# Hybrid decoder layer: two head groups normalised and transposed ahead of the last stick values

### Which function is being tuned?

```python
def group_rms(o, eps=1e-6):
    of = o.reshape(B, S, -1).astype(jnp.float32)
    return (of * lax.rsqrt(jnp.mean(of * of, -1, keepdims=True) + eps)).astype(o.dtype)

def hybrid_mixer(h, ...):
    o_a = banded_window_attention(...)                 # 8 heads x 64 = 512 features
    o_b = g[..., 0:1] * o_cmp + g[..., 1:2] * o_slc + g[..., 2:3] * o_win   # 512 features
    o_c = stick_breaking_attention(...)                # 16 heads x 64 = 1024 features
    merged = jnp.concatenate([group_rms(o_a), group_rms(o_b), group_rms(o_c)], axis=-1) * mix_gain
    return merged @ w_out                              # 2048 x 2048

def reference(x, c, ...):
    h = layer_norm(x) * (1.0 + sc1) + sh1
    y = hybrid_mixer(h, ...)
    x = layer_norm(alpha * x + (1.0 + g1) * y, ln1_g[l], ln1_b[l])
    h = layer_norm(x) * (1.0 + sc2) + sh2
    y = hierarchical_moe(h, ...)                       # 32 experts, top 2 of one group
    x = layer_norm(alpha * x + (1.0 + g2) * y, ln2_g[l], ln2_b[l])
    return x
```

### What does the change do?

Groups A and B get their square sums, power and multiplication while the third stick step is still being prepared. Their eight feature blocks are transposed (16 transposes, banks 5, 6, 7 and 4) between the row sums and the last two stick steps, and ScalarE copies all of them. Group C's squares are taken in three parts, as its stick values come, into `csq`, and a reduction adds the parts. The output projection begins with block 1 of slices 0 and 1 (`AHEAD` = 3 slices in all), then the 16 transposes of group C through banks 0 to 3, then block 1 of slice 2, then block 0 of slices 0 to 2; from slice 3 on the order is as before. The ring slots of slices 0 to 2 come free in block 0's products.

```diff
--- before.py
+++ after.py
@@ -170,7 +170,7 @@
             + do("turn", 5) + w(1) + do("values", 5) + do("z", 0) + w(1) + do("suffix", 0) + w(1)
             + do("sticks", 0) + do("z", 1) + w(1) + do("suffix", 1) + w(1) + do("sticks", 1)
             + do("z", 2) + do("z", 3) + w(1) + do("suffix", 2) + w(1) + do("suffix", 3) + w(1)
-            + do("row", 4) + do("sticks", 2) + do("sticks", 3) + do("columns", 4)),
+            + do("row", 4) + do("turn_ab", 0) + do("sticks", 2) + do("sticks", 3) + do("columns", 4)),
         (5, [("wout", k, 0) for k in range(KC)]),
     ]
     assert next(rest, None) is None
@@ -191,6 +191,8 @@
 N_SMALL = 11
 
 SUM_BANKS = (2, 3, 4, 5, 2, 3, 4, 5)
+AB_BANKS = (5, 6, 7, 4)
+AHEAD = 3
 X1T_BANKS = ((0, 1, 2, 3), (2, 3, 2, 3))
 MOE_STEPS, MOE_FLUSH_STEPS, MOE_START_STEPS = 1, 12, 3
 MOE_PASS_STEPS = MOE_FLUSH_STEPS + MOE_START_STEPS
@@ -329,6 +331,7 @@
         vblk = sb("vblk", [P, 2, 256])
         cst = sb("cst", [P, 4, TB * HB])
         ssq = sb("ssq", [P, TB, 3])
+        csq = sb("csq", [P, TB, 3])
         minus_half = sb("minus_half", [P, TB * 3])
         lg = sb("lg", [P, TB, NG + NE])
         r1 = sb("r1", [P, 10, TB])
@@ -377,8 +380,8 @@
                              "o_full"))
         z_done, l_done, sp_done, zr_done, clamp_done, a_done, oc_full = (
             sem(n) for n in ("z_done", "l_done", "sp_done", "zr_done", "clamp_done", "a_done", "oc_full"))
-        sq_done, merged_ready, mT_full, mT_even, mT_odd = (
-            sem(n) for n in ("sq_done", "merged_ready", "mT_full", "mT_even", "mT_odd"))
+        sq_done, merged_ready, ab_turned, ab_copied, c_turned, c_even, c_odd = (
+            sem(n) for n in ("sq_done", "merged_ready", "ab_turned", "ab_copied", "c_turned", "c_even", "c_odd"))
         y_full, nb_ready, xn2_ready, route_mm, rtab_ready, rank_full, route_ready = (
             sem(n) for n in ("y_full", "nb_ready", "xn2_ready", "route_mm", "rtab_ready",
                              "rank_full", "route_ready"))
@@ -638,10 +641,12 @@
                 st.wait()
             assert st.n == POOL_STICK, st.n
 
-            norms[0] += 1
-            pool.wait_ge(var_ready, norms[0])
-            flat = ssq[:].rearrange("p c g -> p (c g)")
-            g.tensor_tensor(flat, flat, minus_half[:], ALU.pow).then_inc(rstd_ready, 1)
+            for lo, hi in ((0, 2), (2, 3)):
+                norms[0] += 1
+                pool.wait_ge(var_ready, norms[0])
+                part = ssq[:, :, lo:hi]
+                power = minus_half[:, 0:TB * (hi - lo)].rearrange("p (c g) -> p c g", c=TB)
+                g.tensor_tensor(part, part, power, ALU.pow).then_inc(rstd_ready, 1)
             for c in (0, 0, 1, 1):
                 rsqrt_variance(c)
 
@@ -763,16 +768,33 @@
                     act.wait_ge(o_full, b)
                 sc.copy(ptw, psf[:, 0:3 * BN]).then_inc(pt_taken, 1)
 
-            def squares(blocks, groups):
-
-                for blk in blocks:
-                    for gi in groups:
-                        lo, hi = ((0, 512), (512, 1024), (1024, 2048))[gi]
-                        if squared[0]:
-                            act.wait_ge(sq_done, squared[0])
-                        sc.activation(ptw[:, 0:hi - lo], merged[:, blk, lo:hi], ACT.Square,
-                                      accum_out=ssq[:, blk, gi:gi + 1]).then_inc(sq_done, 1)
-                        squared[0] += 1
+            def square(src, total):
+
+                if squared[0]:
+                    act.wait_ge(sq_done, squared[0])
+                sc.activation(ptw[:, 0:src.shape[1]], src, ACT.Square, accum_out=total).then_inc(sq_done, 1)
+                squared[0] += 1
+
+            def squares_ab():
+
+                for blk in range(TB):
+                    for gi in (0, 1):
+                        square(merged[:, blk, gi * 512:(gi + 1) * 512], ssq[:, blk, gi:gi + 1])
+
+            def squares_c(part):
+
+                first, last = ((0, 1), (2, 2), (3, 3))[part]
+                act.wait_ge(small_taken, small_turn("sticks", last, 0) + 1)
+                for blk in range(TB):
+                    square(merged[:, blk, 1024 + first * 256:1024 + (last + 1) * 256], csq[:, blk, part:part + 1])
+
+            def take_turned_ab():
+
+                for b in range(4):
+                    act.wait_ge(ab_turned, b + 1)
+                    for k in (2 * b, 2 * b + 1):
+                        sc.mul(featT[:, k, :], ps[:, AB_BANKS[b], (k % 2) * SEQ:(k % 2 + 1) * SEQ],
+                               gaincol[:, k:k + 1]).then_inc(ab_copied, 1)
 
             squared = [0]
 
@@ -832,16 +854,20 @@
                     act.dma_start(rowg, ln1_g[0:1, :].partition_broadcast(P)).then_inc(ln_in, 16)
                     act.dma_start(rowb, ln1_b[0:1, :].partition_broadcast(P)).then_inc(ln_in, 16)
                 if (kind, a) == ("z", 1):
-                    squares(range(TB), (0, 1))
-            act.wait_ge(small_taken, len(small_uses))
-            squares(range(TB), (2,))
-            for b in range(1, 8, 2):
-                act.wait_ge(mT_full, b + 1)
-                for k in (2 * b, 2 * b + 1):
+                    squares_ab()
+                elif (kind, a) == ("suffix", 3):
+                    squares_c(0)
+                elif kind == "turn_ab":
+                    take_turned_ab()
+                elif kind == "sticks" and a > 1:
+                    squares_c(a - 1)
+            for b in (1, 3):
+                act.wait_ge(c_turned, b + 1)
+                for k in (8 + 2 * b, 9 + 2 * b):
                     sc.mul(featT[:, k, :], ps[:, b, (k % 2) * SEQ:(k % 2 + 1) * SEQ],
-                           gaincol[:, k:k + 1]).then_inc(mT_odd, 1)
-
-            act.wait_ge(mT_full, 8)
+                           gaincol[:, k:k + 1]).then_inc(c_odd, 1)
+
+            act.wait_ge(c_turned, 4)
             act.dma_start(tokens[:], x.rearrange("(c p) d -> p c d", p=P)).then_inc(xr_in, 16)
 
             def take_turned_rows(c, n):
@@ -1209,6 +1235,14 @@
                     last = mm(ps[:, bank, 256 + i * HD:256 + (i + 1) * HD], s[:, 1024 + at * P:1024 + (at + 1) * P],
                               value[:, 1, v0:v0 + HD], start=False, stop=True)
                 last.then_inc(oc_full, 1)
+
+            def turn_merged(t, bank):
+
+                for k in (2 * t, 2 * t + 1):
+                    for c in range(TB):
+                        last = pe.transpose(ps[:, bank, (k % 2) * SEQ + c * P:(k % 2) * SEQ + (c + 1) * P],
+                                            merged[:, c, k * P:(k + 1) * P], ident[:])
+                return last
 
             pe.wait_ge(xnT_copied, 8)
             for kind, a, b in SCHEDULE[:FIRST_WOUT]:
@@ -1273,18 +1307,14 @@
                     suffix_sums(a)
                 elif kind == "sticks":
                     stick_values(a)
-
-
-            pe.wait_ge(merged_ready, 6)
-            pe.wait_ge(ada_taken, 2)
-            for b in range(8):
-                for k in (2 * b, 2 * b + 1):
-                    for c in range(TB):
-                        last = pe.transpose(ps[:, b, (k % 2) * SEQ + c * P:(k % 2) * SEQ + (c + 1) * P],
-                                            merged[:, c, k * P:(k + 1) * P], ident[:])
-                last.then_inc(mT_full, 1)
-            pe.wait_ge(mT_even, KC // 2)
-            pe.wait_ge(mT_odd, KC // 2)
+                elif kind == "turn_ab":
+                    pe.wait_ge(merged_ready, 4)
+                    pe.wait_ge(clamp_done, 4)
+                    for t in range(4):
+                        if AB_BANKS[t] == 4:
+                            pe.wait_ge(proj_taken, 2 * len(WIN_GROUPS))
+                        turn_merged(t, AB_BANKS[t]).then_inc(ab_turned, 1)
+
 
             def out_product(c, j, k):
                 n = index_of("wout", k, 0)
@@ -1309,7 +1339,23 @@
                               start=k == 0, stop=k == KC - 1)
                 return last
 
-            for k in range(KC - HELD):
+            pe.wait_ge(ab_copied, 8)
+            for k in range(AHEAD):
+                arrived(pe, index_of("wout", k, 0))
+                if k == AHEAD - 1:
+                    pe.wait_ge(merged_ready, 6)
+                    pe.wait_ge(ada_taken, 2)
+                    for t in range(4):
+                        turn_merged(4 + t, t).then_inc(c_turned, 1)
+                for j in range(4):
+                    out_product(1, j, k)
+            pe.wait_ge(c_even, 4)
+            pe.wait_ge(c_odd, 4)
+            for k in range(AHEAD):
+                for j in range(4):
+                    last = out_product(0, j, k)
+                last.then_inc(pe_freed, 1)
+            for k in range(AHEAD, KC - HELD):
                 arrived(pe, index_of("wout", k, 0))
                 for c in range(TB):
                     for j in range(4):
@@ -1767,29 +1813,39 @@
                     dve.wait_ge(zr_done, a + 1)
```

(40 more changed lines are left out.)

### What does the profiler show before the change?

The page is one execution under the profiler, slowest core; times in us unless marked ns, Lnnn a source line. Parts: engine busy times, 40 slices in busy tenths (PEclk is TensorE's granted clock), DMA queues, the critical chain, the costliest instruction groups (busy, mean ns, idle before and its releaser), DMA issues.

```text
span 1548.5 us, 17830 instructions
## 1 busy us (share of the span) xinstructions
PE 1466.5 (95%) x6955; PEld 777.6 (50%) x6959; DVE 567.5 (37%) x864; ACT 158.6 (10%) x296; POOL 71.1 (5%) x84
## 2 busy tenths in 40 slices
PE   5899999999989999999999999999999999999994
PEld 3678886788554464444444444434434434434331
DVE  4663657666762272222222222222212212222246
ACT  1001201133310030000000000000000000000000
POOL 6900000000000010000000000000000000000000
PEclk9999999999989989999999999999999999999997
DMA  9999779669757658999999999999999999999993
GB/s 393 414 401 393 297 292 383 245 255 384 305 215 282 271 211 357 377 414 421 422 422 422 422 421 422 421 422 421 423 421 423 422 422 422 421 422 422 421 422 135
DMA packets 81306, 576.10 MB, mean 372 GB/s; under 512 B 10226, under 2 KB 10610, under 8 KB 11378
## 3 DMA queue, kind: packets, MB, share of 16 engines
q1 hardware_dynamic: 78480, 568.36, 89.5%
q10 hardware_dynamic: 2788, 7.21, 1.2%
HBM read 573.18 MB, written 2.10 MB: 372 GB/s over the span
## 4 chain that ended last, share of the span: by engine, by line
PE 77%; DMA 14%; DVE 3%; ACT 1%; issue 0%; SPq 0%; POOL 0%; DVEq 0%; POOLq 0%
PE ps L1401 24%; DMA ring<-in_w_down 14%; PE ps L984 11%; PE ps L1427 8%; PE ps L1375 8%; PE ps L1291 7%; PE ps L1366 6%; PE ps L1010 4%; PE ps L1130 1%; PE ps L1108 1%; PE ps L1003 1%; PE ps L1185 1%; DMA ring<-in_w_mod 1%; PE ps L1119 1%; PE ps L993 0%
## 5 line engine op out<-in xcount | busy, mean ns | idle before, releaser
L1401 PE MATMUL ps<-ring,keyval 128*64 128x512 f32 x1384 | 383.6, 594 | 0.0
L1401 PEld LDWEIGHTS ps<-ring,keyval 128*64 128x64 f32 x1384 | 120.1, 137 | 200.7 <-issue 197.0
L984 PE MATMUL ps<-featT,ring 128*128 128x256 f32 x928 | 215.6, 387 | 5.3 <-DVE featT L1524 3.5
L2003 DVE TENSOR_SCALAR keyval<-ps,cols 128x128 f32<-128x128 f32 x256 | 87.4, 404 | 295.1 <-PE ps L1375 295.1
L1427 PE MATMUL ps<-ring,work 128*64 128x512 f32 x640 | 173.6, 600 | 22.8 <-DMA ring<-in_w_down 22.8
L984 PEld LDWEIGHTS ps<-featT,ring 128*128 128x128 f32 x928 | 177.7, 195 | 30.9 <-issue 4.7
L1982 DVE TENSOR_TENSOR featT<-featT,ps 128x512 f32<-128x512 f32 x112 | 75.6, 685 | 208.8 <-PE ps L1366 208.8
L1375 PEld LDWEIGHTS ps<-work,queryT 128*128 128x128 f32 x1024 | 122.8, 192 | 37.4 <-issue 37.4
L1375 PE MATMUL ps<-work,queryT 128*128 128x128 f32 x1024 | 126.3, 277 | 2.0 <-DVE work L1991 2.0
L1366 PE MATMUL ps<-keyval,work 128*128 128x512 f32 x240 | 120.0, 612 | 0.0
L1401 PE MATMUL ps<-bias,keyval 128*64 128x512 f32 x264 | 116.9, 595 | 0.0
(11 more groups left out here) (301 smaller groups left out, 1245.0 us busy)
## 6 DMA issues: line engine op xcount, KB each, us to landing
ring<-in_w_gate SPq DMA_DIRECT2D x92, 1024.0 KB, 20.8
ring<-in_w_up SPq DMA_DIRECT2D x81, 1024.0 KB, 21.3
ring<-in_w_down SPq DMA_DIRECT2D x80, 1024.0 KB, 19.2
ring<-in_w_ada SPq DMA_DIRECT2D x64, 1024.0 KB, 7.5
ring<-in_w_in SPq DMA_DIRECT2D x40, 1024.0 KB, 9.5
ring<-in_w_mod SPq DMA_DIRECT2D x32, 1024.0 KB, 13.6
bias<-in_w_down SPq DMA_DIRECT2D x31, 1024.0 KB, 18.5
g1b<-in_w_up SPq DMA_DIRECT2D x30, 1024.0 KB, 22.9
```

The source lines that it names most:

```text
L984: return mm(ps[:, b, half * SEQ:(half + 1) * SEQ], lhsT, featT[:, k, :], start=first and half == 0, stop=final, skip_group_check=True)
L1401: last = mm(ps[e * WIN:(e + 1) * WIN, m, :], x_pair[:, k, e * WIN:(e + 1) * WIN], slots[pair_slot(j + e, first)][:, kk * BN:(kk + 1) * BN] ...
L2003: ins = dve.tensor_scalar(x_pair[:, k, :], ps[:, 6 + b % 2, (k % 4) * P:(k % 4 + 1) * P], cols[:, 3, k:k + 1], cols[:, 2, k:k + 1], ALU.mu ...
```

### How long did it take before?

| what | value |
|---|---|
| median of 3 runs | 1551.25 us (1550.51 to 1553.72) |
| the profiled execution | 1550.21 us, span 1548.5 us |
| TensorE (PE) busy | 1466.5 us, 95% of the span |
| VectorE (DVE) busy | 567.5 us, 37% |
| ScalarE (ACT) busy | 158.6 us, 10% |
| GpSimd (POOL) busy | 71.1 us, 5% |
| read from HBM | 573.18 MB, 372 GB/s over the span |
| chain that ended last | PE 77%, DMA 14%, DVE 3%, ACT 1% |

### Did it help?

Faster: a run takes 0.62% less time than it did.

| kernel | median us | range | runs |
|---|---|---|---|
| before | 1553.72 | 1550.51 to 1558.04 | 5 |
| changed | 1542.51 | 1541.59 to 1544.42 | 5 |

The ratio is 0.9938, with a 95% interval of 0.9919 to 0.9958: 9.6 us faster, between 6.5 and 12.6 us, so the gain is clear of the noise though it is under 1%. (The two medians alone are 11.2 us apart.) The profiled executions took 1550.21 and 1542.09 us.

The account below looks back on a forecast made before the run. The prediction took TensorE to be bound by a serial tail before the output products. Idle time filled, 7.3 us, and clock kept, 2.3 us, were summed to 9.5 us, less about 1 us: 1542.6 us, range 1540.3 to 1547.0.

Parts of the forecast that it names:

- the expert stage starting earlier with it: After the output products: expert loads are released by TensorE's progress, so the expert stage starts earlier and little gain is lost.
- wait term: At the head of the output projection: 7.3 us of TensorE's idle time filled with transposes and products.
- clock term: At the transposes behind the 6.3 us gap, where the granted clock was 0.54: 2.3 us of clock kept.
- size of a product: Output products ahead of the third group's transposes: 32.85 / 76 = 0.43 us each, eight filling 436.2 to 439.7.
- third group ready at 439.8: Behind columns ending near 436.2: copy, shorter squares, 1.37 us of GpSimd and half of 3.00 us of multiplications end near 439.8.
- discount of about 1 us for the ring: In the output products: three ring slots free later, sixth weight issued some 8 us ahead of use; about 1 us off.
- way to a slower kernel: Eight more ScalarE copies and later ring releases make TensorE wait twice, clock falls mid-products: 1556 us; chance of slower 0.04.

### Why was the prediction right, and where it was off?

The main cause of the measured outcome is that TensorE's waits at the head of the output projection were filled with work it had to do anyway. Before, TensorE stood still for 6.34 us between its last column product and the first transpose of `merged`, for 0.98 us between the last transpose and the first output product, and for 0.21 us before the last stick steps: 7.5 us. In the changed kernel there is no such wait. The whole stretch from the end of the row sums to the end of the output products went from 130.8 to 122.2 us. The terms are:

| term | before | changed | difference |
|---|---|---|---|
| waits | 7.53 | 0 | -7.5 |
| 32 transposes | 5.83 | 3.65 | -2.2 |
| last stick steps and columns | 7.36 | 7.12 | -0.2 |
| output products | 110.12 | 111.38 | +1.3 |
| stretch | 130.84 | 122.15 | -8.7 |

The parts add up one by one, in this order, each measured as the same stretch in one trace. With only the norm of two groups moved early (and the third group's squares taken in parts), the wait for the norm was 2.69 us and the stretch 127.3 us, so the shorter chain gives 3.5 of the 8.7 us. With their transposes and copies early as well, but no product ahead of the third group's transposes, it was 126.4 us, 1.0 us more. With the products ahead, 122.2 us, another 4.2 us, the largest part. No single move was the gain.

- **Predicted 1542.6 us, measured 1542.51 us.** The prediction added 7.3 us of idle time and 2.3 us of clock, put the sum at 9.5 us (the two terms make 9.6), and took off 1 us. The direction and the mechanism, idle time filled and the expert stage starting earlier with it, held. That the time agrees to a tenth of a microsecond is luck: steps were off in both directions, and the measured gain itself is only known to be 6.5 to 12.6 us.
- **The wait term, 7.3 us, was right:** 7.5 us.
- **The clock term, 2.3 us, was mis-sized.** The prediction read the low clock (0.54) together with the idle gap and counted all that it cost as kept once the gap was filled. The granted clock fell at the same point, near 435.0, in the changed kernel, where TensorE is never idle, and stayed low until 438.3. The transposes got their 2.2 us back, but the products lost 1.3 us, so the clock term is about 0.9 us. So filling the gap does not prevent the fall. What the gap does go with is a longer time at the low level: 10.2 us with the wait of 6.3 us, 6.8 us in the two kernels that waited 2.7 us for the norm, and 3.4 us in two without a wait (the changed one, and one with four products ahead in place of eight). What brings the fall is not settled. In the changed kernel it came after 6.4 us of unbroken 64-column and 4-column matmuls, and the other four traces that have it had the same run just ahead of it. With four full-width products put in the middle of these, the clock stayed at 1.00 and the stretch fell to 120.8 us, but that is one trace, and the same instructions near 292 us met a fall in four of the six traces and none in the other two. The Trainium skill (TensorE: Matmul & The Clock Gate, the section "Why this matters for your kernels") advises to avoid idle gaps between bursts of matmuls so that throughput does not drop mid-kernel. The trace agrees only in part: without the gap the clock came back sooner, but it fell all the same in the changed kernel. The measurement decides.
- **The size of a product was misread.** The prediction took 0.43 us for one output product; that is one of the two rows that a float32 product leaves in this trace, 256 rows for 128 products, so a product takes 0.86 us. It also had the third group ready at 439.8, just when eight products would end. It was ready at 438.3: the columns ended at 435.7 and not at 436.2, and the chain behind them took 2.6 us and not 3.6, of which 0.66 us are the power on GpSimd, 0.71 us for two values a partition where it had taken 1.37 for six. The eight products ended at 444.0. The description of the kernel has the same slip: its 256 output products are 128. The error cost the forecast nothing, as the work is only moved and the wait was covered either way; with four products ahead instead of eight the stretch was 122.5 us, the same within 0.3 us.
- **The discount of about 1 us for the ring did not come.** After the head of eight products and 16 transposes, the other 240 rows of products ran unbroken in 103.02 us, 0.43 us a row at the full clock; no output weight was waited for. The 1 us taken off for nothing happened to offset most of the 1.4 us by which the clock term was too large.
- **The way to a slower kernel (ScalarE overloaded by its early copies, TensorE waiting twice) did not open.** ScalarE's eight early copies took 3.02 us from 427.3 on and were done before the last stick values needed it. Behind the output products the rest took 991.3 us against 990.7, so nearly all of the gain reached the end.

Not shown: why one variant (no product ahead) met the low clock once more at the start of the expert stage, 6.71 us instead of 3.81 for its first 32 rows of gather products. Falls also move from one execution to the next over the same instructions, and the scatter of the times goes with the granted clock: of 35 executions of the kernel before, the four with a mean of 0.975 or less took 1557.6 to 1561.0 us, and the seven with 0.983 or more 1546.8 to 1549.2 us.

### What carries over to other kernels?

When an engine that does all the work stands still behind a chain of small steps on other engines, first ask which of its coming work doesn't need that chain: here two of the three head groups were long finished, and their transposes and first products covered the rest. Size the filler by the wait that is left (2.7 us, four products) and count instructions against rows of the trace before dividing a duration by a row count. Judge such a change of half a per cent by the same stretch in several traces, as medians of ten runs scatter by as much as the parts that are compared. Trust a wait that comes and goes with the edit, as here 2.7 us, more than a fall of the clock seen in one trace.

### What did the runs show of the hardware that was not expected?

- The granted clock of TensorE fell to the 1.2 GHz level while the engine was busy without a break, after 6.4 us of float32 matmuls of 64 and 4 columns. Before, it was low from 435.0 to 445.3 and in the changed kernel from 434.9 to 438.3; in the one trace with 3.5 us of 512-column products between the last two stick steps it stayed at 1.00.
- Falls move between executions. From 292 to 294 us, in a part of the program that is the same in all six kernels, and with TensorE busy throughout, the granted clock was 0.50 in four traces and 1.00 in two.
- The GpSimd power took 1.37 us for 128x6 values and 0.71 us for 128x2, so its cost at this size isn't all fixed. For 128x1 values it took 0.54 us at 568.80 in the kernel before, and 2.58 us at 560.51, while VectorE ran a 128x2048 instruction.
